# Cached keys laid out by feature, new keys and values stored as the attention uses them: one decoder step on one core

## The chip, the cores and the metric

One core of one Trainium2 chip runs the whole program. The metric is the device time of one execution in microseconds (us), the median of several runs. TensorE (PE) multiplies and transposes, VectorE (DVE) and ScalarE (ACT) work elementwise and empty the accumulation banks, GpSimd (POOL) does a few fills and sums, SyncE (SP) issues most of the transfers. ScalarE and GpSimd issue some transfers too.

## What is computed

The reference is one inference step of one decoder layer, for 1024 prompt tokens and for 8 cached sequences of 8 new tokens each, so 1088 tokens in all. What matters here:

```
proj = rmsnorm(x) @ w_in            # q, k, v (12 heads x 64), convolution parts, gates
for g, (win, dil) in enumerate(((128, 1), (512, 4), (2048, 16))):   # 4 heads each
    kv = stack([k_g, v_g], axis=2)
    prompt: each query attends to itself and t-d, ..., t-window;  rows_g = kv[:, -min(win, 1024):]
    cached: k_all = concat([cache_k, k]); v_all = concat([cache_v, v]);  rows_g = kv
            s = q . k_all[idx] * SCALE + bias;  o = softmax(s) @ v_all[idx]
att = the three groups merged by a softmax over their log-sum-exps
m = sigmoid(ga) * (att @ w_att_out) + sigmoid(gb) * (gated_conv @ w_conv_out)
x = x + m @ w_o;  x = x + relu(rmsnorm(x) @ w_ff1)^2 @ w_ff2;  final rmsnorm
```

Outputs are the two token streams, the new key and value rows of each group (prompt and cached sequences, as `(..., rows, 2, 4, 64)`), and the convolution states. Of each cache, 1152 keys and as many values a sequence are within reach of the new tokens: 128 of the first group, 512 of the second, 512 of the third.

## The kernel before

Activations lie with features on partitions, as `xhi` and `xlo` (a float32 number split in two parts), and every large product is three matmuls a tile: high by high, high by low, low by high. A *step* multiplies 128 output features by all tokens in three chunks of 352, 368 and 368 tokens (`chunk`, L750), 24 matmuls each for the 1024-feature input. The weights of a step are loaded by SP (`weights`, L443), their high part is cast by ScalarE (`split_hi`), their low part subtracted by VectorE (`split_lo`); two buffers alternate by the parity of the step. SP waits for the low part of step s-2 before it loads the weights of step s.

**Steps 0 to 17** give q (0 to 5), k (6 to 11) and v (12 to 17), 128 features each. ScalarE and VectorE copy the three chunks into a staging tile `stg` (`qkv_step`), with the tokens of a group ordered by residue of its dilation, and ScalarE's queue stores it by feature to the scratch `d_T`. For k and v alike, TensorE turns the staged tile in the step behind it (`turn`, L817: groups of four, four and one transposes, one behind each chunk), VectorE and ScalarE copy the result into `tm`, and ScalarE's queue stores that token-major (`token_major_store`): to the scratch `d_tm`, from which the attention reads its values, and to the key and value outputs, four or five transfers a part.

**Steps 18 to 29** are the convolution's projections with the prompt attention between their chunks (`pair`): q and k from `d_T`, v from `d_tm`.

**Steps 30 to 45** go with the eight cached sequences, two a sequence (`sample` on each engine): one with the convolution's output weights (512 features in, 12 matmuls a chunk), one of the second gate (24 a chunk). For a sequence SP loads keys as they lie in the cache, token by token, into `kvc` (four transfers, `key_loads`), queries and own keys (five), and values (seven, `value_loads`). TensorE turns the keys, 18 transposes in five groups (`turn_keys`), into banks 6 and 7; ScalarE and VectorE copy them into `kTs`. Then come the scores (`sample_scores`) behind the third chunk of the first step, the row maxima and the probabilities turned within the second step, and the values behind it (`sample_values`); the output of a sequence is turned in the next one (`turn_sample_out`). The copy of the turned probabilities counts on the same semaphores `kt_pe` and `kt_d` as the keys.

Between the first two sequences lies a chain of its own. SP loads the prompt attention's statistics into `cf` (18 small transfers) ahead of the next convolution weights; VectorE and ScalarE work out the merging coefficients in the first sequence (`coefficients`, up to L2088); SP stores them to `d_c` (L604), waits for the stores, and loads the first slice of outputs and coefficients (`combine_loads`, L552), which VectorE combines in the second sequence (`combined`, L2098) ahead of its copy of the probabilities and the sums that lead to L2162. Each later sequence combines the slice of the one before.

SP's order in a sequence is: keys, queries, gate weights, the next convolution weights, then, once the values of the sequence before are used (`sv_pe`), its values and the combine loads. Later come the first gate and the merge (46 to 61), the output projection (62 to 69) and the MLP, which read nothing that the change lays out anew.

Of the kernel before, what the change touches and what calls it, by code (L numbers as in the profile page):

```python
# [9 lines left out]
ACT = mybir.ActivationFunctionType  # L33
ALU = mybir.AluOpType
AX_X = mybir.AxisListType.X
ds = bass.ds
# [143 lines left out]
def build(nc, x_p, x_s, ckv, state, w_in, w_att, w_conv, w_o, conv_w, conv_b, rel_bias, g_mix,  # L180
          g_mlp, w_ff1, w_ff2, g_fin, selector, identity, y_p, y_s, kvp, conv_p, kvs, conv_s):
# [82 lines left out]
    kvc = at("kvc", [P, TILES, 2 * GW], RB)  # L264
    kTs = at("kTs", [P, 2, TILES * P], RB + 18432)
# [31 lines left out]
    d_T = scratch("d_T", [3, ATT_W, TOK])  # L297
    d_tm = scratch("d_tm", [2, NG, TILES, P, GW])
# [42 lines left out]
    kt_pe, kt_a, kt_d = sem("keys_turned"), sem("keys_by_act"), sem("keys_by_dve")  # L341
# [56 lines left out]
    TM_STORES = (4, 4, 5)  # L398

    def tm_total(par):  # L400
        return 16 * sum(TM_STORES[k // 2] for k in range(par, 6, 2))

    def tm_before(k, i):

        return i * tm_total(k % 2) + 16 * sum(TM_STORES[j // 2] for j in range(k % 2, k, 2))

# [35 lines left out]
    def _(sp):  # L442
# [39 lines left out]
        for p in range(2):  # L482
            sp.wait_ge(stg_st[p], 16 * 4)
            sp.wait_ge(tm_st[p], tm_total(p) + 16 * TM_STORES[0])
        sp.wait_ge(toe_st, 16 * 13)

        def pair(g, i):
# [4 lines left out]
            sp.dma_start(qT[:], d_T[0, rows_, 0:SEQ]).then_inc(u_in, 16)  # L492
            sp.dma_start(kT[:], d_T[1, rows_, 0:SEQ]).then_inc(u_in, 16)
# [8 lines left out]
            sp.dma_start(vU[:], d_tm[1, g, 0:8, :, ds(i * P, P)].rearrange("i p e -> p i e")).then_inc(uv_in, 16)  # L502
# [5 lines left out]
        for p in range(2):  # L508
            sp.wait_ge(stg_st[p], 16 * 9)
            sp.wait_ge(tm_st[p], 2 * tm_total(p))  # L510
# [15 lines left out]
        def key_loads(b):  # L526

            sp.dma_start(kvc[:, 0, 0:GW], ckv[0][0, ds(b, 1), :, 0].rearrange("b m h e -> (b m) (h e)")).then_inc(k_in, 16)
            sp.dma_start(kvc[:, 1:5, 0:GW], ckv[1][0, ds(b, 1), :, 0].rearrange("b (m r) h e -> (b m) r (h e)", r=4)).then_inc(k_in, 16)
            far = ckv[2][0, ds(b, 1), :, 0].rearrange("b (m r) h e -> (b m) r (h e)", r=16)  # L530
            for q in range(2):
                sp.dma_start(kvc[64 * q:64 * q + 64, 5:9, 0:GW], far[:, 4 * q:4 * q + 4, :]).then_inc(k_in, 16)

        def query_loads(b):

            for h in range(NH):
                half = 64 * (h % 2)
                sp.dma_start(qbd[half:half + 64, h // 2::2, h * T_S:(h + 1) * T_S],
                             d_T[0].rearrange("(g h e) t -> h e g t", g=NG, h=NH)[h, :, :, ds(b * T_S + SEQ, T_S)]).then_inc(q_in, 16)
            sp.dma_start(kst[:], d_T[1].rearrange("(j p) t -> p j t", p=P)[:, :, ds(b * T_S + SEQ, T_S)]).then_inc(q_in, 16)  # L540

        def value_loads(b):

            sp.dma_start(vx[0:32, :, :], ckv[0][0, ds(b, 1), :, 1].rearrange("b (c r) h e -> (b r) c (h e)", r=32)).then_inc(v_in, 16)
            sp.dma_start(kvc[:, 1:5, GW:2 * GW], ckv[1][0, ds(b, 1), :, 1].rearrange("b (m r) h e -> (b m) r (h e)", r=4)).then_inc(v_in, 16)
            far = ckv[2][0, ds(b, 1), :, 1].rearrange("b (m r) h e -> (b m) r (h e)", r=16)
            for q in range(2):
                sp.dma_start(kvc[64 * q:64 * q + 64, 5:9, GW:2 * GW], far[:, 4 * q:4 * q + 4, :]).then_inc(v_in, 16)
            for g in range(NG):
# [2070 lines left out]
```

## Time and profile before

| what | value |
|---|---|
| time, median of 3 runs | 1638.94 us (1637.8 to 1639.9) |
| profiled execution: span, first to last instruction | 1641.0 us |
| TensorE busy, matmuls | 1609.3 us (98%), 11087 |
| VectorE, ScalarE busy | 858.3 us (52%), 569.0 us (35%) |
| TensorE's mean granted clock | 0.995 |
| moved by DMA | 223.16 MB, mean 136 GB/s |
| float32 transposes of staged parts (L831) | 108 |
| float32 transposes of cached keys (L986) | 144 |

For the profiled execution only its span is given, no time around it; it lies 2.1 us above the median. A line names the instruction by its line in the kernel, its engine, its operation and output<-inputs; `[0.80 <-ACT xs]` behind one is how long its engine stood idle before it and what released it. SPq and ACTq are the engines' transfer issues, PEclk the granted share of TensorE's full clock of 2.4 GHz. The duration of a matmul contains its way through the array, so the pace is read from the distance between starts.

### The profile page before, as it was taken

What the parts mean: (1) busy time and instruction counts of PE and PEld (TensorE: products, weight loads), DVE (VectorE), ACT (ScalarE), POOL (GpSimd) and SP (SyncE); (2) the same over time, 40 slices, a digit from 0 to 9 for tenths busy, and PEclk for the clock granted to TensorE, in tenths of its full rate; (3) what the DMA queues carried; (4) which work ended last, traced back from release to release, by engine and by line L of the source; (5) the groups of instructions that cost most, each with busy time, mean ns of one, the idle gap of its engine ahead of it and who ended that gap; (6) DMA issues with size and microseconds to landing.
All of it is one profiled execution on the core that took longest, in us unless ns stands there. A gap on an engine that the chain in (4) does not pass through costs nothing.

```text
span 1641.0 us, 29804 instructions
## 1 busy us (share of the span) xinstructions
PE 1609.3 (98%) x11087; PEld 1556.7 (95%) x11087; DVE 858.3 (52%) x1560; ACT 569.0 (35%) x1057; POOL 76.9 (5%) x101
## 2 busy tenths in 40 slices
PE   8999999999999999999999999999999999999997
PEld 7899998888988999999999999999999999999997
DVE  6112223334644454333666765666666666656685
ACT  5222224433534443111434515233332415151442
POOL 0160000000000000000122000000000000000021
PEclk9999999999999999999999999999999999999998
DMA  5444554233257776623122263544536271635512
GB/s 167 117 139 131 157 183 150 91 103 102 87 149 187 191 194 155 181 92 110 55 93 86 94 208 102 177 137 140 173 109 198 76 237 45 223 96 188 174 33 110
DMA packets 248351, 223.16 MB, mean 136 GB/s; under 512 B 26926, under 2 KB 222342, under 8 KB 248282
## 3 DMA queue, kind: packets, MB, share of 16 engines
q1 hardware_dynamic: 218574, 186.66, 37.5%
q10 hardware_dynamic: 26268, 28.31, 5.1%
q0 software_dynamic: 3440, 7.26, 1.4%
q8 instruction: 45, 0.74, 0.2%
q14 instruction: 24, 0.20, 0.0%
HBM read 153.46 MB, written 71.08 MB: 137 GB/s over the span
## 4 chain that ended last, share of the span: by engine, by line
PE 90%; DVE 3%; ACT 2%; issue 2%; SPq 1%; DMA 1%; ACTq 0%; DVEq 0%; POOL 0%; POOLq 0%
PE bank L764 14%; PE bank L765 13%; PE bank L766 13%; PE bank L1211 7%; PE bank L1212 7%; PE bank L1213 7%; PE bank L1131 6%; PE bank L1130 6%; PE bank L1129 6%; PE bank L885 1%; PE bank L918 1%; PE bank L986 1%; PE bank L831 1%; PE bank L904 1%; PE bank L1036 1%
## 5 line engine op out<-in xcount | busy, mean ns | idle before, releaser
L764 PE MATMUL bank<-xhi,wh 128*128 128x352 f32 (+1 forms) x1104 | 372.3, 337 | 4.0 <-DVE xlo L1878 2.0
L765 PE MATMUL bank<-xlo,wh 128*128 128x352 f32 (+1 forms) x1104 | 360.8, 327 | 0.0
L766 PE MATMUL bank<-xhi,wl 128*128 128x352 f32 (+1 forms) x1104 | 360.5, 327 | 0.0
L764 PEld LDWEIGHTS bank<-xhi,wh 128*128 128x128 f32 x1104 | 207.6, 188 | 15.2 <-issue 7.2
L1211 PE MATMUL bank<-fhi,uh 128*128 128x368 f32 (+1 forms) x672 | 219.9, 327 | 0.4 <-DVE flo L2288 0.3
L1212 PE MATMUL bank<-flo,uh 128*128 128x368 f32 (+1 forms) x672 | 220.0, 327 | 0.0
L1213 PE MATMUL bank<-fhi,ul 128*128 128x368 f32 (+1 forms) x672 | 218.9, 326 | 0.0
L765 PEld LDWEIGHTS bank<-xlo,wh 128*128 128x128 f32 x1104 | 207.9, 188 | 0.0
L766 PEld LDWEIGHTS bank<-xhi,wl 128*128 128x128 f32 x1104 | 207.8, 188 | 0.0
L1656 ACT ACTIVATE uh<-uraw 128x512 fp32r<-128x512 f32 x135 | 85.0, 629 | 338.8 <-PE bank L1213 242.2
L1840 DVE TENSOR_TENSOR wl<-wr,wh 128x1024 fp32r<-128x1024 f32 x70 | 86.2, 1232 | 167.1 <-ACT wh L1311 167.1
L1131 PE MATMUL bank<-tall,ul 128*128 128x272 f32 x480 | 138.7, 289 | 0.0
L1130 PE MATMUL bank<-tall,uh 128*128 128x272 f32 x480 | 138.4, 288 | 0.0
L1129 PE MATMUL bank<-tall,uh 128*128 128x272 f32 x480 | 137.6, 287 | 0.5 <-DVE ul L2250 0.5
L2361 DVE TENSOR_TENSOR acc<-bank,r2b 128x352 f32<-128x352 f32 (+1 forms) x168 | 90.0, 535 | 85.4 <-PE bank L1213 82.4
L1211 PEld LDWEIGHTS bank<-fhi,uh 128*128 128x128 f32 x672 | 126.1, 188 | 1.6 <-DVE flo L2288 0.6
L1213 PEld LDWEIGHTS bank<-fhi,ul 128*128 128x128 f32 x672 | 126.5, 188 | 0.0
L1212 PEld LDWEIGHTS bank<-flo,uh 128*128 128x128 f32 x672 | 126.2, 188 | 0.0
L1129 PE MATMUL bank<-hall,uh 128*128 128x272 f32 x424 | 122.1, 288 | 1.7 <-DVE ul L2250 1.7
L1131 PE MATMUL bank<-hall,ul 128*128 128x272 f32 x424 | 122.4, 289 | 0.0
L1130 PE MATMUL bank<-hall,uh 128*128 128x272 f32 x424 | 122.2, 288 | 0.0
L1311 ACT ACTIVATE wh<-wr 128x1024 fp32r<-128x1024 f32 x70 | 68.6, 979 | 109.8 <-PE bank L766 72.6
(267 smaller groups left out, 2795.1 us busy)
## 6 DMA issues: line engine op xcount, KB each, us to landing
uraw<-in_w_ff_dram SPq DMA_DIRECT2D x128, 256.0 KB, 3.4
xring<-d_x SPq DMA_DIRECT2D x60, 544.0 KB, 4.4
d_x<-xring SPq DMA_DIRECT2D x56, 544.0 KB, 3.1
wr<-in_w_in_dram SPq DMA_DIRECT2D x46, 512.0 KB, 4.2
d_T<-stg ACTq DMA_DIRECT2D x18, 544.0 KB, 2.8
kvc<-in_cache_kv_g_dram SPq DMA_DIRECT2D x16, 512.0 KB, 5.7
kvc<-in_cache_kv_g_dram SPq DMA_DIRECT2D x32, 256.0 KB, 6.7
d_tm<-tm ACTq DMA_DIRECT2D x12, 512.0 KB, 3.9
```

Source lines behind the costliest of these rows:

```text
L764: pe.matmul(bank[c][:, 0:n], wh[st_.p][:, k, :], a, start=(k == 0), stop=False)
L765: pe.matmul(bank[c][:, 0:n], wh[st_.p][:, k, :], b, start=False, stop=False)
L766: last = pe.matmul(bank[c][:, 0:n], wl[st_.p][:, k, :], a, start=False, stop=(k == nk - 1))
L1129: pe.matmul(out, uh[p][:, k, :], a, start=start, stop=False, skip_group_check=True)
L1130: pe.matmul(out, uh[p][:, k, :], b, start=False, stop=False, skip_group_check=True)
L1131: return pe.matmul(out, ul[p][:, k, :], a, start=False, stop=stop, skip_group_check=True)
L1211: pe.matmul(out, uh[p][:, k, :], a, start=(k == 0), stop=False)
L1212: pe.matmul(out, uh[p][:, k, :], b, start=False, stop=False)
L1213: last = pe.matmul(out, ul[p][:, k, :], a, start=False, stop=(k == KF - 1))
L1656: act.activation(uh[(l - 3) % 2][:], src[:], ACT.Copy).then_inc(u_hi, 1)
L1840: dve.tensor_tensor(wl[st_.p][:, 0:nk, :], wr[st_.p][:, 0:nk, :], f32(wh[st_.p][:, 0:nk, :]), ALU.subtract).then_inc(w_lo, 1)
L2361: dve.tensor_tensor(acc[:, 0:n], bank[used[j % 2][c]][:, 0:n], r2b[:, t0:t0 + n], ALU.mult).then_inc(y_t, 1)
```

## The change

The caches are handed to the kernel in another layout, prepared ahead of the launch: keys with features on partitions, in the order that `kTs` has; values in the order of the products. New keys leave the kernel by feature (`k_out`, the same stores that filled `d_T`'s second part, read back by the attention), new values in the tiles of `tm` (`v_out`, read back too); the outputs' own shapes are made from them after the launch. The key parts are not turned, the cached keys neither, and `kvc` and its copies go.

```
@@ qkv steps, ScalarE
-        for kv in range(12):
-            qkv_step(Step(6 + kv), d_T[kv // 6 + 1], kv % 6, kv, kv // 6)
-        token_major(11, 1, 5)
-        token_major_store(11, 1, 5)
+        for k in range(6):
+            qkv_step(Step(6 + k), k_out, k)
+        for k in range(6):
+            qkv_step(Step(12 + k), None, k, k)
+        token_major(5)
+        token_major_store(5)
@@ token_major_store: two transfers a part
+            act.dma_start(v_out[v, :, 0:8, :], tm[v % 2][:, 0:8, :]).then_inc(tm_st[v % 2], 16)
+            act.dma_start(v_out[v, 0:SAMP, 8, :], tm[v % 2][0:SAMP, 8, :]).then_inc(tm_st[v % 2], 16)
...
@@ qkv steps, TensorE
                 chunk(Step(6 + kv), KD, c, xhi, xlo)
-                if kv:
-                    turn(kv - 1, (kv - 1) % 6, c)
+                if kv > 6:
+                    turn(kv - 7, c)
...
@@ SP
         def key_loads(b):
-            (four transfers into kvc)
+            sp.dma_start(kTs[:].rearrange("p h m -> p (h m)"), kcache[ds(b, 1)].rearrange("b p m -> (b p) m")).then_inc(k_in, 16)
         def value_loads(b):
-            (one into vx, three into kvc, three of the own values into vx)
+            sp.dma_start(vS[:].rearrange("p m e -> p (m e)"), vcache[ds(b, 1)].rearrange("b p m -> (b p) m")).then_inc(v_in, 16)
+            sp.dma_start(vx[0:32].rearrange("p c e -> p (c e)"), vnear[ds(b, 1)].rearrange("b p m -> (b p) m")).then_inc(v_in, 16)
+            own = v_out.rearrange("v p i e -> i p v e")[8, ds(b * T_S, T_S)]
+            sp.dma_start(vx[32:32 + T_S, 0:NG, :].rearrange("p g (v e) -> p (g v) e", v=2), own).then_inc(v_in, 16)
...
         sp.wait_ge(s_d, 96)
+        key_loads(0)
+
+        sp.wait_ge(q_zero, 3)
         sp.wait_ge(pt_pe, 53)
-        key_loads(0)
-
-        sp.wait_ge(q_zero, 3)
         query_loads(0)
         value_loads(0)
...
         def sequence_loads(b, last=False):
-            sp.wait_ge(kt_pe, b * 6 - 1)
             sp.wait_ge(xq_pe, b)
             key_loads(b)
...
@@ cached sequences, TensorE
         def sample(b):
             st0 = Step(S_SAMPLE, (2, b))
+            chunk(st0, FC, 0, bhi, blo)
             if isinstance(b, int):
-                chunk(st0, FC, 0, bhi, blo)
                 chunk(st0, FC, 1, bhi, blo)
-                turn_keys(b, 0)
-                turn_keys(b, 1)
                 chunk(st0, FC, 2, bhi, blo)
-                turn_keys(b, 2)
-                turn_keys(b, 3)
                 pe.wait_ge(q_zero, 3)
-                turn_keys(b, 4)
+                sample_scores(b)
             else:
-                turn_keys(b, 0)
-                turn_keys(b, 1)
-                chunk(st0, FC, 0, bhi, blo)
                 turn_sample_out(b - 1)
-                turn_keys(b, 2)
-                turn_keys(b, 3)
+                sample_scores(b)
                 chunk(st0, FC, 1, bhi, blo)
-                turn_keys(b, 4)
                 chunk(st0, FC, 2, bhi, blo)
-            sample_scores(b)
             chunk(st0 + 1, KD, 0, xhi, xlo, k1=4)
...
@@ sample_scores waits for the key load in place of the copies
-            pe.wait_ge(kt_a, b * 3 + 3)
-            pe.wait_ge(kt_d, b * 3 + 2)
+            pe.wait_ge(k_in, b * 16 + 16)
...
@@ ahead of the launch and after it
+def cache_layout(g0, g1, g2):
+    ...
+    keys = keys.reshape(NB_S, 128, TILES, 2, P).transpose(0, 4, 3, 2, 1)
+    ...
+    return (packed(keys).reshape(NB_S, P, 2 * TILES * P), packed(vals).reshape(NB_S, P, 8 * GW),
+            packed(near).reshape(NB_S, 32, 4 * GW))
+def kv_layout(k_out, v_out):
+    ...
+        pair = np.stack([feat_k[g].T, feat_v[g]], axis=1)
+    ...
```

In `sample` of ScalarE and VectorE the five copies of turned keys (`keys_act`, `keys_dve`) go; the probabilities get semaphores of their own. `qT` and `kT` of the prompt attention are read from `d_q` and `k_out`, `vU` from `v_out` with 4 KB in a row.

## Rows read from the trace of the kernel before

**Rows 1.** The page: span, and busy time (share) and instructions of each engine.

```profile
span 1641.0 us, 29804 instructions
...
PE 1609.3 (98%) x11087; PEld 1556.7 (95%) x11087; DVE 858.3 (52%) x1560; ACT 569.0 (35%) x1057; POOL 76.9 (5%) x101
```

**Rows 2.** Waits of TensorE: who for whom, us in total, times, longest.

```profile
PE bank L764 <- DVE xlo L1878: 2.0, 1, 2.0
PE bank L1028 <- DVE sr L2162: 2.0, 2, 1.6
PE bank L1239 <- DVE acc L2453: 1.9, 1, 1.9
...
PE bank L986 <- DVE kTs L2093: 1.3, 1, 1.3
```

**Rows 3.** Windows: second and third cached sequence; last columns clock, DMA share, GB/s.

```profile
488.59:515.81 27.22, 24.29 (x213) 22.26 (x209) 14.57 (x35) 11.59 (x24) 0.00 (x0) 1.00 0.66 176
539.62:563.44 23.82, 23.82 (x213) 22.06 (x209) 11.17 (x23) 10.12 (x20) 0.00 (x0) 1.00 0.78 192
```

**Rows 4.** Timeline, TensorE, first chunks of steps: without turns, then with (start, us).

```profile
93.74 0.32 PE L764 MATMUL bank<-xhi,wh 128*128 128x352 f32 x1
...
105.58 0.32 PE L764 MATMUL bank<-xhi,wh 128*128 128x352 f32 x1
...
128.98 0.32 PE L764 MATMUL bank<-xhi,wh 128*128 128x352 f32 x1
...
141.81 0.32 PE L764 MATMUL bank<-xhi,wh 128*128 128x352 f32 x1
```

**Rows 5.** Timeline, TensorE, in the fifth cached sequence.

```profile
566.66 1.07 PE L986 MATMUL bank<-ident,kvc 128*128 128x128 f32 x8
567.49 0.41 PE L764 MATMUL bank<-bhi,wh 128*128 128x368 f32 x1
...
569.56 0.38 PE L986 MATMUL bank<-ident,kvc 128*128 128x128 f32 x2
569.69 0.41 PE L764 MATMUL bank<-bhi,wh 128*128 128x368 f32 x1
...
571.88 0.64 PE L998 MATMUL bank<-kTs,qbd 128*32 128x256 f32 x8
```

**Rows 6.** SP's issues by time; landing of combine loads (L558); key and value pieces.

```profile
466.22 0.54 SPq L544 DMA_DIRECT2D vx<-in_cache_kv_g_dram  x1
...
470.03 0.74 SPq L581 DMA_DIRECT2D cf<-d_st  x1
...
477.56 0.41 SPq L447 DMA_DIRECT2D wr<-in_w_conv_out_dram  x1
...
493.41 1.26 SPq L604 DMA_DIRECT2D d_c<-cf  x3
...
497.94 0.40 SPq L555 DMA_DIRECT2D cO<-d_O  x1
...
DMA to landing us min/median/max: 3.8/4.5/7.6
...
kvc<-in_cache_kv_g_dram SPq DMA_DIRECT2D x32, 256.0 KB, 6.7
```

**Rows 7.** Timeline, first two cached sequences: TensorE twice, VectorE twice with its waits.

```profile
482.05 0.52 PE L1019 MATMUL bank<-ident,xs 128*128 128x128 f32 x3 [0.80 <-ACT xs L1587]
...
492.49 0.68 DVE L2088 TENSOR_TENSOR cf<-cf 32x128 f32<-32x128 f32 x3
...
508.63 0.96 DVE L2098 TENSOR_TENSOR cO<-cO,cC 128x768 f32<-128x768 f32 x1 [4.63 <-DMA cC<-d_c]
...
514.15 0.19 PE L1028 MATMUL bank<-ident,sr 1*128 1x1 f32 x1 [1.64 <-DVE sr L2162]
```

**Rows 8.** Windows behind the first and third wait of rows 2; columns as in rows 3.

```profile
20.00:24.00 4.00, 3.85 (x15) 3.40 (x16) 2.87 (x7) 3.67 (x7) 0.00 (x0) 0.61 0.54 148
1605.00:1610.00 5.00, 5.00 (x24) 5.00 (x24) 2.47 (x6) 0.72 (x2) 0.00 (x0) 0.50 0.01 3
```

More of the change, by code:

```diff
@@ L396, in split2, with v_rows @@
         return ap.rearrange("p (c n) -> p c n", c=2)
[L398 to L405, printed above, removed]
+    def v_rows(v):
+        return v_out[v].rearrange("p i c -> p (i c)")
     def col(ap, h, n, lo, hi):
@@ L814, in turn_x, with turn @@
                 last.then_inc(x_pe, 1)
[L817 removed]
+        def turn(v, grp):
             if grp == 0:
[L821 removed]
+                pe.wait_ge(stg_a, v + 13)
                 for c in range(3):
[L823 removed]
+                    pe.wait_ge(taken[c], v + 13)
                 pe.wait_ge(bt_a, 3)
                 pe.wait_ge(const_d, 2)
[L828 removed]
+            wait_apart(pe, tab_in, (tm_a if grp == 1 else tm_d, v if grp == 1 else v * 2))
             for i in range(4 * grp, min(4 * grp + 4, TILES)):
                 w = rows_of(i)
[L831 removed]
+                last = pe.transpose(bank[3 + grp][0:w, (i % 4) * P:(i % 4) * P + P], stg[v % 2][:, i * P:i * P + w], ident[:])
             last.then_inc(tm_pe, 1)
@@ L1418, in qkv_step @@
+        def qkv_step(st_, d_part, k, v=-1):
             p, g = k % 2, k // 2
             split_hi(st_ + 1, KD)
-            if above_zero(st_.before * 16):
-                act.wait_ge(stg_st[p], st_.before * 16)
-            if kv is not None and kv > 1:
-                act.wait_ge(tm_pe, 3 * (kv - 1))
+            if st_.c > 1:
+                act.wait_ge(stg_st[p], min(st_.before, 6) * 16)
+            if v > 1:
+                act.wait_ge(tm_pe, 3 * (v - 1))
             chunk_in(st_, 0)
@@ L1947, in _ @@
         for k in (4, 5):
-            qkv_step(Step(k), k, None, 0)
-        for kv in range(12):
-            qkv_step(Step(6 + kv), kv % 6, kv, kv // 6)
-        token_major(11, 1, 5, 0)
-        token_major(11, 1, 5, 2)
+            qkv_step(Step(k), k)
+        for k in range(6):
+            qkv_step(Step(6 + k), k)
+        for k in range(6):
+            qkv_step(Step(12 + k), k, k)
+        token_major(5, 0)
+        token_major(5, 2)
         def bias_scores(g, i, j):
@@ L2609 @@
     given["identity"] = _np.eye(P, dtype=_np.float32)
+    laid = cache_layout(*(_np.asarray(inputs[f"cache_kv_g{g}"]) for g in range(NG)))
+    given["cache_keys"], given["cache_values"], given["cache_near"] = laid
     for name, a in given.items():
```

214 lines of the change are left out of this document (88 added, 126 removed).

## The prediction

> **What bounds the kernel now.** The page's busy shares come first: TensorE works 98% of a span of 1641.0 us, VectorE 52%, ScalarE 35% [rows 1]. What TensorE has to do sets the end, so work taken off it comes off the time wherever nothing else becomes late. The waits of TensorE come second. They are few and short; the reader should see which engines they name, and that after the start none is longer than 2.0 us [rows 2]. The cached sequences come third, as windows: six of the eight repeat in 23.8 us with TensorE busy all through and the granted clock at 1.00; the second takes 27.22 us with 24.29 busy [rows 3]. That one, with the first, is where TensorE already waits on chains of other engines and queues, so there a removed instruction can turn into a longer wait. The timeline comes last, for what the transposes cost.
>
> The sum is made against the profiled span, 1641.0 us. It lies 2.1 us above the median of the three runs (1638.94); no time around the span is shown, so I take the difference off both.
>
> **The change, part by part.**
>
> *Six key parts no longer turned, steps 7 to 12.* Between steps without transposes the same matmul recurs after 105.58 - 93.74 = 11.84 us; with them after 141.81 - 128.98 = 12.83 us [rows 4]. So one turn (nine transposes) costs 0.99 us, the slower entry into the next chunk included. The value parts keep theirs. Gain 6 x 0.99 = 5.9 us, TensorE alone and busy there. With it go two VectorE and one ScalarE copy a turn and the token-major stores; both engines have room (52% and 35%), and no wait of TensorE here names them, so they give nothing further. The new key store replaces the d_T store one for one.
>
> *Eighteen transposes less in each cached sequence.* In a repeating sequence eight take 567.49 - 566.66 = 0.83 us, two take 0.13 [rows 5]. The chunk behind the last two needs 571.88 - 569.69 = 2.19 us for its 12 matmuls, which at an unbroken row's pace (11.84 us / 72 [rows 4]) take 1.97: another 0.22. The first eight are taken at the same 0.83. Sum 2 x 0.83 + 0.13 + 0.22 = 2.0 us. The moved scores cost what they did. They now run two chunks earlier, right behind the previous sequence's output product, so VectorE has its maximum ready sooner; TensorE would come to that output product 0.85 us sooner after the values, and no row shows a wait there now. Six sequences (third to eighth): 6 x 2.0 = 12.1 us with the unrounded 2.01.
>
> The Trainium skill's page "TensorE: Matmul & The Clock Gate", section "Back-to-back issue gap", puts a sustained weight load and matmul of 128 columns at about 81 ns. That would make 4.4 us of the 5.9 and 8.7 of the 12.1, and the time about 1624 us. The rows show 0.83 / 8 = 104 ns for these float32 transposes, and the measurement decides.
>
> *Loads.* Keys come by one transfer in place of four and values by three in place of seven, the same bytes in longer pieces. The trace has no transfer of this shape. Bounds for the queue: each costs SP between nothing and what one of the seven costs now, (470.03 - 466.22) / 7 = 0.54 us [rows 6]; I take 0.54, the nearest row. The keys have one buffer and are asked for when the scores before them are done. After that SP has its other loads to issue, but a sequence has some 22 us, and the transfers of 256 KB that make up today's keys land in 6.7 us [rows 6]. I count it hidden. If the cover were gone, each microsecond late would cost 7 us in all.
>
> *First sequence.* TensorE resumes at 482.05 after a wait [rows 7] on a chain that begins on SP: the convolution weights are asked for at 477.56, behind the 18 coefficient loads that begin at 470.03, behind the value loads that begin at 466.22 [rows 6]. Landing, the cast, the exponential follow, 4.5 us from issue to resuming. The zeroing that lets SP start does not move, and the score transposes' removal does not reach this chain. Three loads instead of seven do: 4 x 0.54 = 2.2 us. So TensorE resumes at about 479.85, though it arrives at least 2.0 us sooner than the present 481.25; waiting there stays near 1 us (0.6 to 1.5).
>
> *Second sequence.* TensorE resumes at 514.15 after 1.64 us [rows 7]. That chain: coefficients ready on VectorE at 493.17 (492.49 + 0.68), three stores from 493.41, combine loads from 497.94 when these have landed [rows 6], VectorE starts the combination at 508.63 when the last has landed, TensorE resumes 5.5 us later [rows 7]. After the change the coefficients are ready at 493.17 - 2.2 = 491.0. The stores now take 4.5 us behind four loads of values issued just before; with those issued earlier I take 3.9 (bounds 3.4 and 4.5). The combine loads take 10.7; their last pieces landed in 7.6 us against a median of 4.5 [rows 6], so the bounds are 7.6 and 10.7 and I take 10.0, near the row. Then 491.0 + 3.9 + 10.0 + 5.5 = 510.4: gain 3.8 us up to this point (2.4 with both upper bounds, more than 6 with both lower), the first sequence's included. TensorE arrives at 512.51 - 2.2 - 2.0 - 1.3 (the wait on a copy of turned keys, gone [rows 2]) = 507.0. So it now waits 3.4 us where it waited 1.64: about half of what the first two sequences save on TensorE is given back.
>
> *Clock.* Two waits of 2.0 and 1.9 us [rows 2] stand right before stretches at 0.61 and 0.50 of the clock, that is at 1.2 GHz for part or all of them; the one of 1.64 us left it at 1.00 [rows 8, 3]. A wait of 3.4 us is beyond both, so I let the clock fall. The price I take from the first stretch, which like this one goes on with full chunks: 4.0 x (1 - 0.61) = 1.6 us lost; the bounds are 0 and 2.5 (5.0 x 0.50).
>
> **Sum.** 5.9 + 3.8 + 12.1 - 1.6 = 20.2 us. Span 1620.8, median 1638.94 - 20.2 = 1618.7 us.
>
> **Rivals.**
>
> A. The forecast, 1618.7 us, chance 0.50; its own range 1617 to 1620.5.
>
> B. *The waits stay short.* If the stores and combine loads come at their lower bounds, TensorE hardly waits in the second sequence and the clock holds: 5.9 + (514.15 - 507.0 = 7.15) + 12.1 = 25.1, time 1613.8; with no fall of the clock but the wait as above 1617. For it: the queue has fewer, longer transfers. Against: the 10.7 us belong to loads that the change does not touch. Chance 0.25.
>
> C. *The waits deepen.* Upper bounds in the second sequence and the clock falling after both waits: 5.9 + 2.4 + 12.1 - 2 x 1.6 = 17.2, time 1621.7. For it: the first wait may reach 1.5 us, close under those that precede a fall. Chance 0.14.
>
> D. *Transfers bound the sequences.* The same bytes in a shorter period: a DMA share of 0.78 at 23.82 us [rows 3] becomes 0.85 at 21.8 if a byte costs the same. If loads keep the period at 23.8, the 12.1 vanish: 5.9 + 3.8 - 1.6 = 8.1, time 1630.8. Against: the share would stay under 1, and pieces grow from 1 KB to 8 KB and more. Chance 0.07.
>
> E. *Slower: the one key buffer.* The scores wait for one load of 1.2 MB that can't start before the scores before it. Asked for some 6 us into a sequence (three value loads and the combine loads are issued first) and needed 2.4 us into the next, it has 18 us. It decides from 18 us on, and eats the whole gain at 18 + 20.2 / 7 = 20.9 us; at 24 us of landing it costs 7 x 6 = 42 and the time is 1638.94 - 20.2 + 42 = 1661. For it: no transfer of this size and shape is in the trace, and one that used few DMA engines would be that slow. Against: 256 KB pieces land in 6.7 us with others beside them. Chance 0.03; 0.01 is left for what I have not seen.
>
> **Numbers.** The time is that of A. The range 1613 to 1623 takes in B, A and nearly all of C and leaves out D and E, somewhat under 2 in 10 with the edges. A measurement of this kernel can tell about 0.2%, 3.3 us, from no change. Faster: A, B, C and D, 0.96; within: 0.01; slower: E, 0.03.
>
> **What would show it.** Matmuls 11087 - 198 = 10889. Steps 7 to 12 recurring after 11.84 us, later ones after 12.83 (else the first term falls). Third to eighth sequences at 21.8 us, TensorE busy throughout; a wait of the scores on the key load would be E, a period near 23.8 D. In the first sequence a wait of about 1 us before the probability transposes, released by ScalarE's exponential; in the second one of 3 to 4 us before the weights' transpose (sr), released by VectorE, which itself waited for the combine loads, and behind it a dip of the granted clock. No such wait, or a clock that holds, is B. I'd be wrong altogether if a stretch far from these lost time: nothing in the later stages reads what is changed.

## The result and the profile after

The changed kernel took 1621.2 us (median of 4 runs, 1620.0 to 1626.5) beside 1639.4 for the kernel before in the same session; the ratio is 0.9887, with a 95% interval of 0.9868 to 0.9907. A second session, in the first experiment below, gave 1622.9 against 1640.7, 0.9894 (0.9874 to 0.9913). It is faster by about 18 us, 1.1%. The forecast was 1618.7.

The page of the profiled execution (time 1621.55 us, 1.75 of it around the span), beside [rows 1]:

```profile
span 1619.8 us, 29031 instructions
...
PE 1584.0 (98%) x10889; PEld 1533.6 (95%) x10889; DVE 842.9 (52%) x1532; ACT 554.0 (34%) x1027; POOL 76.8 (5%) x101
```

TensorE has 198 matmul rows less and is busy 25.3 us less. The span is only 21.2 us shorter, so TensorE stands idle 4 us longer, and the waits tell where. TensorE's waits after the change, beside [rows 2] (who waits for whom, us in total, times, longest):

```profile
PE bank L977 <- DVE sr L2070: 4.6, 3, 3.6
PE bank L849 <- DVE st L1882: 2.8, 3, 1.7
PE bank L968 <- ACT xs L1499: 2.3, 1, 2.3
...
PE bank L1177 <- DVE acc L2361: 1.9, 1, 1.9
```

L977 is the old L1028, the transpose of the weights row; it waited 2.0 us in all and now waits 4.6. L968, the transposes of the probabilities, waited 0.8 and now waits 2.3. L849, the scores of the prompt attention, waited once for 1.7 us and now waits 2.8 in all. The wait on a copy of turned keys is gone with the copy.

Steps 7 to 12 are the steps that turned key parts. The first chunk of a step, TensorE's timeline, beside [rows 4]; the first three starts lie in the key steps, the last two in the value steps:

```profile
115.08 0.32 PE L728 MATMUL bank<-xhi,wh 128*128 128x352 f32 x1
126.92 0.32 PE L728 MATMUL bank<-xhi,wh 128*128 128x352 f32 x1
138.75 0.32 PE L728 MATMUL bank<-xhi,wh 128*128 128x352 f32 x1
...
199.04 0.41 PE L728 MATMUL bank<-xhi,wh 128*128 128x352 f32 x1
211.87 0.41 PE L728 MATMUL bank<-xhi,wh 128*128 128x352 f32 x1
```

11.84 and 11.83 us from key step to key step, 12.83 from value step to value step: the turns are gone from the first and still in the second.

Windows of the changed kernel (columns as in [rows 3]): a repeating sequence, which took 23.82 us before:

```profile
527.40:549.26 21.86, 21.86 (x192) 20.33 (x191) 9.89 (x22) 8.68 (x17) 0.00 (x0) 1.00 0.74 207
```

TensorE is busy in all of its 21.86 us, and the share of the DMA engines is 0.74, under the 0.78 of before: no load bounds it. The loads of keys land in 8.7 us (median; at most 9.1), and no wait of the scores names them.

The timeline of the first, the second and the last sequence, beside [rows 7]:

```profile
457.60 0.40 PE L728 MATMUL bank<-bhi,wh 128*128 128x352 f32 x1 [0.81 <-DVE blo L1918]
...
475.65 0.52 PE L968 MATMUL bank<-ident,xs 128*128 128x128 f32 x3 [2.29 <-ACT xs L1499]
...
486.10 0.68 DVE L2002 TENSOR_TENSOR cf<-cf 32x128 f32<-32x128 f32 x3
...
490.92 0.40 PE L728 MATMUL bank<-xhi,wh 128*128 128x352 f32 x1 [0.80 <-ACT bb L1489]
...
501.64 0.96 DVE L2008 TENSOR_TENSOR cO<-cO,cC 128x768 f32<-128x768 f32 x1 [6.63 <-DMA cC<-d_c]
...
507.16 0.19 PE L977 MATMUL bank<-ident,sr 1*128 1x1 f32 x1 [3.63 <-DVE sr L2070]
...
640.65 0.19 PE L977 MATMUL bank<-ident,sr 1*128 1x1 f32 x1 [0.62 <-DVE sr L2070]
```

The sequences begin at 457.60. Before, they began at 462.63, and TensorE passed the same two waits at 482.05 and 514.15: 19.42 and 51.52 us into them. Now it passes them after 18.05 and 49.56. So the first two sequences gain 1.96 us up to that point, although 36 transposes (4.0 us by [rows 5]) are gone.

SyncE's issues behind it, beside [rows 6]:

```profile
457.92 3.59 SPq L506 DMA_DIRECT2D qbd<-d_q  x4
...
462.20 0.54 SPq L512 DMA_DIRECT2D vS<-in_cache_values_dram  x1
...
463.68 0.76 SPq L546 DMA_DIRECT2D cf<-d_st  x1
...
471.28 0.41 SPq L418 DMA_DIRECT2D wr<-in_w_conv_out_dram  x1
...
486.81 1.27 SPq L568 DMA_DIRECT2D d_c<-cf  x3
490.72 0.40 SPq L520 DMA_DIRECT2D cO<-d_O  x1
491.16 2.49 SPq L523 DMA_DIRECT2D cC<-d_c  x2
```

The query issues and the first two issues of coefficients in the kernel before:

```profile
462.96 2.58 SPq L538 DMA_DIRECT2D qbd<-d_T  x4
...
498.38 1.26 SPq L558 DMA_DIRECT2D cC<-d_c  x2
```

From the first value load to the convolution weights SyncE now needs 9.08 us instead of 11.34: the 2.2 us that four loads less were to give. It reaches the first value load 4.60 us into the sequences instead of 3.59, because the four query issues ahead of it take 3.59 us instead of 2.58. One of the coefficient issues is long as well (1.83 us instead of 0.61).

And the window behind the 3.63 us wait (columns: PE busy, then clock, DMA share, GB/s), with its counterpart behind the tail's 1.9 us wait, where before stood 0.50 [rows 8]:

```profile
507.00:512.00 5.00, 4.81 (x35) 0.66 0.52 171
...
1588.50:1593.50 5.00, 5.00 (x45) 1.00 0.00 0
```

The clock fell behind the first, as forecast; behind the second it stayed up this time, though the wait is the same. Up to that wait in the tail (1603.83 before, 1587.38 now) the trace is 16.45 us shorter; the other 4.8 of the span's 21.2 are this one clock. The later profile of each kernel (below) passes the wait at 1605.34 and 1586.58; over both profiles the mean distance is 17.6 us, close to the 18.2 and 17.8 of the medians.

### The profile page after: what moved, and what is told of

The parts are those of the page before. It is cut to its first block, busy times and chain, and to the rows that moved or that the text cites. A ratio compares the mean times of both kernels' runs of the same rounds, so it can differ in the third digit from the quotient of the medians.

```text
span 1619.8 us, 29031 instructions
## 1 busy us (share of the span) xinstructions
PE 1584.0 (98%) x10889; PEld 1533.6 (95%) x10889; DVE 842.9 (52%) x1532; ACT 554.0 (34%) x1027; POOL 76.8 (5%) x101
## 4 chain that ended last, share of the span: by engine, by line
PE 88%; DVE 4%; issue 2%; ACT 2%; DMA 1%; SPq 1%; ACTq 0%; DVEq 0%; POOL 0%; POOLq 0%
PE bank L728 14%; PE bank L729 13%; PE bank L730 13%; PE bank L1149 7%; PE bank L1150 7%; PE bank L1151 7%; PE bank L1069 6%; PE bank L1068 6%; PE bank L1067 6%; PE bank L849 1%; PE bank L882 1%; PE bank L868 1%; PE bank L985 1%; PE bank L1038 1%; DVE acc L2361 0%
## 5 line engine op out<-in xcount | busy, mean ns | idle before, releaser
L2158 DVE TENSOR_TENSOR ul<-uraw,uh 128x512 fp32r<-128x512 f32 x135 | 94.5, 700 | 14.2 <-ACT uh L1568 14.2
```

Of the source, the lines that this page charges most:

```text
L2158: dve.tensor_tensor(ul[p][:], src[:], f32(uh[p][:]), ALU.subtract).then_inc(u_lo, 1)
```

## Experiments

Each is an edit of the changed kernel, but for the two that profile a kernel again. Times from TensorE's first product of the sequences (457.60 in the profile above) are called "into the sequences".

**The changed kernel again.** No edit.

> The changed kernel as it is, for a closer ratio and a second profile. Theory 1 (the 4.7 us of the tail are chance: the same 1.9 us wait of TensorE on VectorE's acc was followed by a granted clock of 0.50 in the profile of before and by 1.00 in that of after; the 0.71 us wait in the second group's first pair too, where one issue of ScalarE's queue took 2.15 us instead of its usual 0.34): the ratio is 0.989 to 0.990, since before and after fall into the slow tail equally often; this second profile may well show the dip in the tail; the wait in the pairs is gone or elsewhere. Theory 2 (both belong to the change): the tail runs at 1.00 again and the pair waits again at the same place. Both: 10889 matmuls, sequences of 21.86 us, 5.8 us off steps 7 to 12, a wait of 3 to 4 us before the weights' transpose of the second sequence, and a fall of the clock behind it.

1622.9 us, ratio 0.9894. In the profile the sequences again repeat after 21.86 us; TensorE waits 2.38 us in the first, 3.04 in the second and 0.56 in the last, and passes the first two 17.89 and 48.62 us into them. The window behind the second:

```profile
506.00:511.00 5.00, 5.00 (x33) 0.50 0.50 165
```

The tail kept its clock again. The wait in the third group's first pair was 0.4 us instead of 0.71, with another of ScalarE's issues long (0.93 us). Both are what theory 2 expected, with the pair's wait in another size; for the tail, the second profile of the kernel before, below, speaks against it.

**The sequences' transposes back on TensorE.**

```
+        for n, (hp, tile) in enumerate(KEYS[j]):
+            pe.transpose(bank[6][:, n * P:(n + 1) * P], kTs[:, hp, tile * P:(tile + 1) * P], ident[:])
```

(18 per sequence, at the old places; the scores behind them.)

> The changed kernel with the 18 transposes of each sequence put back on TensorE, at their old places, from the loaded keys into a bank that nobody reads; no copies by ScalarE and VectorE, no other loads. It takes the change's TensorE work of the sequences back and leaves its transfers. Theory 1 (the gain of the sequences is TensorE's transposes alone, and the waits of the first two sequences eat a part of it): it is 11 to 13 us slower than the changed kernel (third to eighth sequences at 23.8 us, 6 x 1.96 = 11.8; the first two lose some 1.5 us less than 2 x 1.96, as the waits shrink to about 0.3 us in the first and under 2 us in the second), about 1632 to 1634; if the clock then holds, some 2 us less. Theory 2 (the transfers in larger pieces or the copies taken off ScalarE and VectorE give part of the gain): under 9 us slower.

1629.5 us, ratio 0.9929 (0.9911 to 0.9946). The profile's third sequence onward:

```profile
520.68 0.28 PE L970 MATMUL bank<-ident,sm 128*1 128x128 f32 x1
...
544.50 0.28 PE L970 MATMUL bank<-ident,sm 128*1 128x128 f32 x1
```

23.82 us, as before the change. Up to the wait in the tail it is 10.2 us slower than the second profile of the changed kernel (1596.76 against 1586.58) and 9.4 slower than the first, under the 11 to 13 expected. The medians differ by 6.6 us only; the profiled execution itself, at 1635.7 us, was the slowest of its four, with a fallen clock in the tail. In the first two sequences the 36 transposes cost almost nothing: TensorE passes the weights' transpose 48.79 us into the sequences, against 48.62 without them. It waits 0.3 us in the first and 2.2 in the second instead of 2.4 and 3.0. So there the end is set by the other chain, and TensorE's work taken off it turned into waiting. Theory 1 holds for the repeating sequences, which take their whole 1.96 us again without any copies and with the new loads. The sum lies between the two theories by the trace, and under the 9 us of theory 2 by the medians.

**The key parts turned in steps 7 to 12.**

```
-                if kv > 6:
-                    turn(kv - 7, c)
+                if kv:
+                    turn(kv - 1, c)
```

(with the copies on both engines, and the turned key parts stored to a scratch tensor)

> The changed kernel with the key parts turned in steps 7 to 12 again: 54 transposes, their copies by ScalarE and VectorE, and a store of the turned parts to a scratch tensor by ScalarE's queue. Theory 1 (the term of the steps is nine transposes a step at 0.11 us on TensorE): 5.6 to 6.0 us slower than the changed kernel, about 1627, with 12.8 us from step to step instead of 11.84, and everything behind it as in the changed kernel. Theory 2 (part of the 5.8 us was the clock or a wait that the copies and stores caused): more than 7 us or under 4.5 us.

1626.3 us, ratio 0.9913 (0.9892 to 0.9934), 3.4 us above the changed kernel. From the second step's first chunk to the first pair's scores the profile has 198.10 us (67.44 to 265.54) against 192.30 without the turns: 5.80, the term as forecast. But what stands behind did not stay as it was: the third sequence's maxima come 60.34 us into the sequences instead of 62.60. Its profile lost clock behind a 2.19 us wait on the store of the gates and none behind the weights' transpose, where it waited only 0.92. By the time alone theory 2 (under 4.5 us) would hold; the steps themselves show the term. The copies and the store came back with the transposes here, so the run does not part them; but no wait of TensorE over 0.45 us stands in these steps, with or without turns.

SyncE's first query issues were not long in this profile:

```profile
463.80 2.66 SPq L507 DMA_DIRECT2D qbd<-d_q  x4
```

The first sequence's wait was 1.65 us, and TensorE passed it 17.15 us into the sequences, 2.28 us sooner than in the kernel before.

**Loads in pieces of 1 KB.**

```
...
+            for q in range(2):
+                piece = lambda ap: (ap[:, 0:2048].rearrange("p (n two c) -> p n two c", two=2, c=256)[:, :, q, :])
+                sp.dma_start(piece(to), piece(of)).then_inc(k_in, 16)
+            sp.dma_start(to[:, 2048:2304], of[:, 2048:2304]).then_inc(k_in, 16)
```

(values alike, in two loads)

> The changed kernel with the keys and the far values of a sequence loaded in pieces of 1 KB, as before the change, instead of 9 and 8 KB: the same bytes, three loads for the keys instead of one, two for the values instead of one. Theory 1 (the waits of the first two sequences come from the order of SP's queue and the chain behind it, not from the size of the pieces): within 1.5 us of the changed kernel, the first sequence's wait 2 to 3 us (three more issues of some 0.6 us stand ahead of the conv weights), the second's 3 to 4 us. Theory 2 (the large pieces hold the DMA engines, so that the issues of the queries take up to 3.6 us, and that the store of d_m lands after 7.1 us instead of 3): the query issues fall to about 0.6 us, d_m lands in 3 to 4 us, the 0.80 us wait at the second sequence's gate chunk goes, the first sequence's wait falls to about 1 us, and the kernel is 1 to 3 us faster than the changed one.

1624.7 us, ratio 0.9903 (0.9886 to 0.9921): not faster, in the trace 3.5 us slower than the second profile of the changed kernel and 2.7 slower than the first. The issues of the first queries take 3.53 us again, and the store of the gates lands after 7.0. Theory 2 is out: the queue is as slow here without the long pieces. The landing of the query loads is shorter (median 4.4 us, as before the change, against 6.2), but no wait of TensorE had named them. Theory 1's size was off: the first wait was 3.22 us and the clock fell behind it too. TensorE's timeline:

```profile
475.65 0.52 PE L974 MATMUL bank<-ident,xs 128*128 128x128 f32 x3 [3.22 <-ACT xs L1505]
...
508.50 0.23 PE L983 MATMUL bank<-ident,sr 1*128 1x1 f32 x1 [3.51 <-DVE sr L2076]
```

The window behind the first of them:

```profile
476.00:481.00 5.00, 5.00 (x23) 0.66 0.94 237
```

**The convolution weights asked for earlier.**

```
         query_loads(0)
         value_loads(0)
+        conv_weights(1)
...
-        conv_weights(1)
         sequence_loads(1)
```

> The changed kernel with one load moved: the conv weights of the second sequence are issued behind the first sequence's values, ahead of the 18 loads of statistics instead of behind them. Theory 1 (the 2.3 us wait of TensorE in the first sequence, forecast at about 1, hangs on when these weights land, since ScalarE splits them ahead of the exponential): the issue moves from 471 us to about 464, ScalarE's split waits no longer, the 2.3 us wait goes, the first sequence is 2 us shorter, the coefficients and the combine loads come 2 us earlier too, the second sequence keeps a wait of 3 to 4 us and the fall of the clock; 1.7 to 2.5 us faster than the changed kernel in the trace. Theory 2 (the exponential is late for the scores' or the bias's sake): the wait stays above 1.5 us.

1618.2 us, ratio 0.9867 (0.9842 to 0.9891). The first sequence's wait is gone; SyncE, ScalarE and TensorE in the timeline:

```profile
462.10 0.40 SPq L418 DMA_DIRECT2D wr<-in_w_conv_out_dram  x1
...
467.63 1.06 ACT L1249 ACTIVATE wh<-wr 128x1024 fp32r<-128x1024 f32 x1 [4.78 <-DMA wr<-in_w_conv_out_dram]
...
471.60 0.49 PE L968 MATMUL bank<-ident,xs 128*128 128x128 f32 x3
...
502.38 0.19 PE L977 MATMUL bank<-ident,sr 1*128 1x1 f32 x1 [2.65 <-DVE sr L2070]
```

In the changed kernel ScalarE's split stood at 473.92, behind 9.67 us of waiting for these weights. The exponential follows the split, so theory 1 holds. The third sequence's maxima come 57.6 us into the sequences, 4.9 earlier and not 2: behind the 2.65 us wait the clock held in this profile.

**The combination made later, in every sequence.**

```
-            if above_zero(b):
-                combined(b - 1)
             gated(b, st0 + 1, 0)
...
+            if above_zero(b):
+                combined(b - 1)
+                combined_lo(b - 1)
```

(on VectorE, behind the sample's output; on ScalarE its copy behind the store of the gates)

> The changed kernel with the combination of the prompt's three groups moved on two queues: VectorE makes it behind the output of the sample's attention instead of ahead of the gates, ScalarE copies it behind the store of the gates. TensorE's work and all loads stay. Theory 1 (TensorE's 3 to 3.6 us wait in the second sequence is VectorE standing before the combine loads, with the weights' four small operations behind it, and the fall of the clock follows from that wait): the wait shrinks to under 1 us, the clock stays at 1.00 behind it, the other sequences keep 21.86 us, and the trace is 4.5 to 6 us shorter than the changed kernel's at the end of the sequences. Theory 2 (the combination is late for the next sequence as well: it holds VectorE and ScalarE at the start of the third, and the wait only moves there): under 2 us.

1628.1 us, ratio 0.9919 (0.9896 to 0.9941), slower than the changed kernel. Theory 1 holds for the wait, but neither theory had the loss behind it. The second sequence's wait is gone, the clock stays, and the third sequence's maxima come 57.0 us into the sequences, 5.5 earlier, as theory 1 had it. The loss is elsewhere, at the end of the last sequence:

```profile
642.49 0.60 SPq L418 DMA_DIRECT2D wr<-in_w_att_out_dram  x1
...
648.64 0.42 ACT L1249 ACTIVATE wh<-wr 128x256 fp32r<-128x256 f32 x1 [9.29 <-DMA wr<-in_w_att_out_dram]
648.96 0.74 ACT L1479 ACTIVATE ats<-bank 64x8 f32<-64x8 f32 x4
...
650.36 2.24 PE L1038 MATMUL bank<-ident,xp 128*128 128x128 f32 x9 [5.70 <-ACT ats L1479]
```

The window behind that wait:

```profile
650.00:655.00 5.00, 4.64 (x17) 0.50 1.04 331
```

Behind the last sequence SyncE asks for the last combine loads when the combination before them is made, and only behind those for the next weights. ScalarE waits for these weights, TensorE for ScalarE's copy behind that: 5.7 us, and the clock at 0.50. The cover that was lost is a queue, two stages on.

**The second wait filled with work for nobody.**

```
+            for _ in range(fill):     # 22, in the second sequence alone
+                pe.matmul(bank[6][:, 0:P], ident[:], ident[:], start=True, stop=True)
             wait_apart(pe, tab_in, (al_d, b * 4 + 4))
```

> The changed kernel with 22 products of the identity with itself (some 2.3 us of TensorE, into a bank that nobody reads) ahead of the weights' transpose of the second sequence, which is written out for it; nothing else. TensorE gets its weights at the same time as before, but stands idle for only about 1 us. Theory 1 (the 1.6 to 2.6 us lost behind that wait are the granted clock, which falls after an idle TensorE): the transpose starts at the same time from the start of the sequences (48.6 to 49.6 us), the clock behind it stays at 1.00, and the third sequence's maxima come 11.4 us after it, against 13.0 and 14.0 in the two profiles of the changed kernel: 1.6 to 2.6 us shorter. Theory 2 (the clock falls for another reason, such as the loads or the other engines): the same 13 to 14 us.

1623.4 us, ratio 0.9903 (0.9881 to 0.9925), the same as the changed kernel's. The filling came out twice as long as I had it: such a product is two rows, starting 0.11 us apart, not one. The timeline, and the window behind the transpose:

```profile
503.76 5.07 PE L977 MATMUL bank<-ident 128*128 128x128 f32 x44
508.76 0.22 PE L979 MATMUL bank<-ident,sr 1*128 1x1 f32 x1
...
520.09 0.27 PE L961 MATMUL bank<-ident,sm 128*1 128x128 f32 x1
```

```profile
509.00:514.00 5.00, 5.00 (x88) 1.00 0.67 214
```

So the weights, ready at 506.99, wait 1.8 us for TensorE. Still it answers the question: from their transpose to the third sequence's maxima it takes 11.33 us with the clock at 1.00, against 12.96 and 13.98 in the two profiles of the changed kernel. The seven other profiles of the new layout in which the clock stayed up there have 11.32 to 11.40 us. So the 1.6 and 2.6 us are the price of the fallen clock. That TensorE's idling brings the fall rests on this one filled profile and on the falls behind long waits listed further below.

**Both moves.** The two edits above together: `conv_weights(1)` behind `value_loads(0)`, and the combination behind the sample's output in every sequence.

> The changed kernel with both moves, the conv weights ahead of the statistics and the combination behind the sample's output. Theory 1 (the two waits of the first two sequences and the clock behind the second are what the change did not deliver): they add up to 6.5 to 8 us in the trace, TensorE is busy throughout all eight sequences, time about 1614. Theory 2 (a third wait stands behind them: the store of d_m that lands after 7 us, or the scores on the second sequence's queries): 3 to 5 us, and the first or second sequence shows a wait over 1 us on one of these.

1624.6 us, ratio 0.9899 (0.9882 to 0.9917). Neither theory: no wait over 0.8 us is left in the first seven sequences, the third's maxima come 54.4 us into them (8.1 earlier than in the changed kernel, just above theory 1's sum), and the end of the last sequence gives it back with a wait of 5.43 us, as above.

**The combination later in the second sequence alone.** 
```
         sample(0)
-        with dve.Fori(1, NB_S) as b:
+        sample(1, late=True)
+        with dve.Fori(2, NB_S) as b:
```

(the same on ScalarE; `late` puts the combination behind the sample's output; the convolution weights stay moved)

> The changed kernel with the conv weights ahead of the statistics, and the combination moved behind the sample's output in the second sequence alone (written out for it on VectorE and ScalarE), so that the last sequence makes its combination as early as in the changed kernel. Theory 1 (the 5.4 and 5.7 us wait behind the last sequence with both moves came from the last but one combination being made late, which the loads of the last one wait for): the first two sequences are as with both moves (third sequence's maxima 54.4 us after the first product of the sequences, against 62.5 and 62.6 in the changed kernel), the wait behind the last sequence is gone, the trace is 8 us shorter than the changed kernel's at the wait in the tail, time about 1614. Theory 2 (ScalarE and VectorE then fall behind in all sequences): the wait stays in part, 3 to 5 us shorter.

1616.4 us, ratio 0.9864 (0.9848 to 0.9881). The maxima come 54.1 us into the sequences and the long wait at the end is gone. The last sequence waits 0.8 and 0.6 us, and a wait of 1.6 us stood in the third group's first pair, so that up to the tail's wait it is 6.1 and 6.9 us shorter than the two profiles of the changed kernel (1580.52), not 8. Theory 1 holds, a little short.

**The tail's wait filled.** On top of the run before:

```
+            if j == 1:
+                for _ in range(6):
+                    pe.matmul(bank[7][:, 0:P], ident[:], ident[:], start=True, stop=True)
             pe.wait_ge(y_t, 184 + j - 1 if j >= 2 else 168 + FIRST_POS[(6 + j, j)])
```

> The same as the one before it, and in the tail six products of the identity with itself (0.23 us each by the run with 22 of them, 1.4 us in all, into a bank that nobody reads) in the 1.86 us that TensorE waits there for VectorE's sum. Theory 1 (after that wait the granted clock falls in some executions and not in others, which costs up to 4.8 us): the wait falls to under 0.6 us, the clock stays at 1.00 in every profile, the least time is the same as without them within 0.5 us, the slowest ones go; the median is 1 to 3 us lower. Theory 2 (the clock falls for another reason): median the same, or the dip shows behind the filled wait.

1615.5 us, ratio 0.9857 (0.9841 to 0.9873). The wait fell to 0.53 us and the clock held in this profile, but the time cannot be told from the run before (medians 0.9 us apart), and the last kernel below, which has the same filling, lost clock in the five us behind it all the same. So filling most of this wait does not secure the clock; theory 1 does not stand.

**The kernel before, again.**

> The kernel before, unchanged, for a second profile. Theory 1 (the granted clock in the tail and the time that ScalarE takes for its issues in the third group's first pair vary from execution to execution in both kernels): steps 7 to 12 at 12.83 us, sequences at 23.82 us, the wait of 1.6 us in the second sequence without a fall of the clock again; the tail with or without its dip; TensorE's first pair of the third group between 31.6 and 33.2 us, as in the nine profiles of the changed layout so far. Theory 2 (the pair's 0.5 to 1.5 us are the new layout's, whose values come from the attention's own tiles in runs of 4 KB): 31.65 us again.

One time, 1639.5 us. Window behind the tail's wait:

```profile
1606.50:1611.50 5.00, 5.00 (x44) 1.00 0.02 3
```

Here the kernel before keeps the clock that it lost in [rows 8]. Over twelve profiles of both kernels and their variants the same wait of 1.84 to 1.88 us stands there unfilled: from its end to the first sum of squares it is 20.4 us in five of them and 21.9 to 25.2 in seven. The tail's 4.8 us are chance, and no part of the change. The pair, though, took 31.59 us, as in the first profile (31.65); the eleven profiles of the new layout up to here have 31.62 once and 32.06 to 33.75 otherwise, 32.55 in the mean. For the pair this speaks for theory 2, with about 0.9 us, but on two profiles against eleven. Long issues of ScalarE occur in the kernel before too: in this profile an output store in the first pair, which the change removes, took 1.77 us, and the pair 0.75 us more than in the first profile. Over all pairs, from the first scores to the first product of the sequences, the kernel before took 197.1 and 197.8 us, the eleven 198.0 in the mean.

**The pairs' values in pieces of 512 bytes.** On top of the filled tail:

```
+            for q in range(2):
+                sp.dma_start(vU[:].rearrange("p (n two) e -> p n two e", two=2)[:, :, q, :], own[:, :, q, :]).then_inc(uv_in, 16)
```

> The kernel with the filled tail, and the values of every pair loaded in pieces of 512 bytes, as before the change, by two loads of half of the tiles each instead of one load in pieces of 4 KB. Theory 1 (the 4 KB pieces are what lengthens one of ScalarE's issues behind them in the third group's first pair: from its issue of d_O to its first z it takes 2.9 us in both profiles of before and 2.8 to 4.9, mostly over 3.4, in eleven of the new layout): it takes 2.8 to 3.0 us, TensorE's pair lasts 31.6 us instead of 32.5 (0.4 to 2.1 us less than the others), time about 0.9 us lower. Theory 2 (not the pieces, but what else is in flight there, as the weights loaded 0.7 us later or the stores that went): 3.4 us or more, no gain, or the second issue on SyncE's queue costs something.

1614.5 us, ratio 0.9840 (0.9825 to 0.9854), the lowest, though not told apart from the run before. The pair took 31.87 us, and ScalarE 3.04 us from d_O to z: between the two theories' values, from one profile. Its d_st issue still took 1.14 us instead of 0.34. The timeline (ScalarE's issue, the filled wait), and the window behind the wait: 

```profile
394.24 1.14 ACTq L1463 DMA_DIRECT2D d_st<-stT  x1
...
1579.28 0.42 PE L1178 MATMUL bank<-fhi,lh 128*128 128x320 f32 x1 [0.54 <-DVE acc L2372]
```

```profile
1580.00:1585.00 5.00, 5.00 (x38) 0.84 0.00 0
```

Whether the size of the pieces is what lengthens ScalarE's issues there stays open.

## Why the prediction was right, and where it was not

The direction holds, and the time lies in the stated range of 1613 to 1623: 1621.2 and 1622.9 us against 1618.7, some 18 us gained where 20.2 were forecast. It lies above the forecast's own range, which ended at 1620.5. By its steps, in the first profile of each kernel, up to the wait in the tail:

| step of the forecast | forecast | measured |
|---|---|---|
| steps 7 to 12 | 5.9 | 5.8 |
| first two sequences, to the weights' transpose | 3.8 | 1.96 (2.90 in the second profile) |
| six sequences | 12.1 | 11.76 |
| clock behind the second's wait | -1.6 | -1.57 (-2.59) |
| last sequence's wait | none | -0.62 (-0.56) |
| third group's first pair | none | -1.17 (-0.50) |
| start, up to the first steps | none | +0.41 |

The sum of the measured column is 16.6, and the trace has 16.45.

*Steps and repeating sequences.* Both terms were read from distances between recurring matmuls, and both came within 0.35 us. Putting the transposes back one part at a time gave 5.80 us in the steps and 23.82 us for a sequence again. By an estimate from the 81 ns of the Trainium skill's "TensorE: Matmul & The Clock Gate", section "Back-to-back issue gap", a sequence would have given 18 x 0.081 = 1.46 us. The trace does not agree: it gave 1.96, 109 ns a transpose.

*First two sequences: the step that failed.* The forecast gave them 3.8 us, and they gave 1.96. The chain was the right one, and each of its links can be laid beside the forecast; what failed is that SyncE's issues were left at the length that they had. Four loads less gave 2.26 us of SyncE's time (2.2 forecast). But the four query issues ahead of them took 3.59 us instead of 2.58, and so the first sequence gained 1.37. TensorE's wait there grew to 2.3 us instead of staying near 1, also because TensorE arrived 2.86 us sooner and not 2.0: two short waits on copies of turned keys (0.34 and 0.52 us) went too. In the second, the coefficients follow 11.13 us after TensorE resumes, as before, and the stores took 3.9 us, as forecast. The combine loads took 10.9 where I had taken 10.0. Their last piece landed within 6.6 us of its issue, not 7.6, but one issue among them took 1.83 us. Without such an issue they took 10.31 in the second profile of the changed kernel, and 9.79 in the second of the kernel before, so the 10.0 itself was no bad value.

These long issues come and go. The last of the four query issues takes 1.3 to 1.5 us in eight of the twelve profiles of the new layout, and 0.61 in the other four and in both of the kernel before; in seven of the twelve, and in neither of before, one of the combine loads' issues takes 1.1 to 1.9 us. Where the query issues were short and the rest of the chain stood as here (the steps' transposes back), the first sequence gained 2.28 us, the 2.2 of the forecast. What lengthens them stays open: with loads in pieces of 1 KB both were long as well. The 3.63 us wait came out near the forecast 3.4 by luck, because TensorE too arrived 1.6 us later than I had it, 0.8 of them behind the store of the gates, which landed after 7.1 us instead of 3.5.

*Clock.* The fall was forecast from the two waits of 2.0 and 1.9 us, and it came in the profiles of the changed kernel at the price taken, 1.57 us, or just over the upper bound, 2.59. The rule behind it is weaker than I had it. Behind 3.04 to 5.70 us of waiting the clock fell each time (six cases). Behind 2.65 and 2.11 it held, once each; behind 2.2 to 2.4 it held in the first sequence of four profiles and fell in the second sequence of two; and in the tail 1.9 went both ways in one and the same kernel.

*What was not on the list.* "Nothing in the later stages reads what is changed" is true of the data and not of the queues. The last sequence is the first one over again: the gate weights are asked for behind six combine loads, at 625.21, land 7.5 us later, and TensorE, now 2 us sooner at the place, waits 0.6. And one or two of ScalarE's issues in the third group's first pair were longer; whether the new value load beside them is the cause stays open.

*Rivals.* B fell, since the waits grew. C's waits that deepen are what came, and its 1621.7 is next to the measured times, but in part by luck: of its upper bounds the stores stayed at 3.9 and only the combine loads reached theirs, its second fall of the clock behind the first wait did not come, and what stood in its place was the pair and the last wait. D fell: period 21.86, DMA share 0.74. E fell: the one key load lands in at most 9.1 us of the 18 that it has.

The moves show what was within reach: with both waits gone the second sequence ends its part 8 us earlier, and the kernel takes 1614.5 to 1616.4 us.

## What to carry to other kernels

Work taken off the busiest engine is worth its full price only where that engine is busy on both sides of it; price each stage with the chain that ends second, and give the issues in that chain a spread from several profiles: here single ones took 0.9 to 1.2 us longer than one profile had shown. When a stage gets shorter, look at the loads that are asked for behind others on the same queue: here both ends of the loop, the first and the last sequence, became late for one set of weights behind a row of small loads. And a move that removes a wait in a loop should be followed to the loop's last turn, where another queue may depend on the old order.

## What the runs showed of the hardware

- TensorE's clock after a short idle time is not settled by the length of the wait: 20.4 or 25.2 us for the same tail of the same kernel, with the clock at 1.00 or at 0.50, the level of 1.2 GHz. Filling 1.3 of the 1.9 us did not exclude it (0.84 over the five us behind a wait of 0.54).
- A product of the 128x128 float32 identity with itself is two rows in the trace, starting 0.11 us apart; a transpose of such a tile is one, at 0.11 (1.96 us for 18).
- An issue of a transfer on ScalarE's queue takes 0.34 us as a rule, and up to 3.0 us in the same place of another variant, whose edit does not touch it. SyncE's query and coefficient issues take 0.6 to 0.7 us in the median, and single ones up to 1.9.
- The store of the gates, 544 KB, lands in 3.0 to 3.3 us in the median of its eight, and in at most 6.5 in the second and later sequences. In the first sequence it took 6.2 to 8.5 us in all twelve profiles of the new layout, whether the values beside it came in pieces of 8 KB or of 1 KB, and 3.5 and 4.6 us in the two of the kernel before.
